# The expert rows of a mixture-of-experts layer: seven experts' rows added by GpSimd in the eighth expert, the eighth's brought to token order by a 0/1 product

## What was changed

The eighth expert's rows no longer go through DRAM. While the eighth expert runs, GpSimd gathers all picks (a pick of the eighth expert reads a row with a factor of 0), multiplies each by its factor and adds it to `xres`. After the eighth expert, a 0/1 matrix `place_T` (made by two PE transposes, copied by ScalarE) times `y_rows` in fp32 gives the rows in token order in four PSUM banks, VectorE adds them to `xres` with a gate, and the output is stored in four quarters. Outside the `If`, GpSimd gathers all rows once more at the end and waits for them; they are used only if the second pass ran.

```diff
@@ -209,14 +209,18 @@
         ("scores", [P, 2, 3 * P], F32), ("probsT", [P, 2, 3 * P], F32), ("sstat", [P, 2, 8], F32)])
 
     (rows_back, xeTh, xeTl, eTh, eTl, xe_nat, y_rows, place_m, esil, e_nat, route, top8, topi, posm,
-     slot_sum, slot_of_pick, flag) = area(0, [
+     slot_sum, slot_of_pick, flag, parts) = area(0, [
          ("rows_back", [P, NB, 2, D], F32), ("xeTh", [P, KD, P], F32R), ("xeTl", [P, KD, P], F32R),
          ("eTh", [P, ED // P, P], F32R), ("eTl", [P, ED // P, P], F32R), ("xe_nat", [P, D], F32), ("y_rows", [P, D], F32),
          ("place_m", [P, NB, P], F32),
          ("esil", [P, 2, TILE], F32), ("e_nat", [P, 2, TILE], F32),
          ("route", [P, 9, NB, NEXP], F32), ("top8", [P, NB, 8], F32), ("topi", [P, NB, 8], U32),
          ("posm", [P, NB, NEXP], F32), ("slot_sum", [P, 2 * NB], F32), ("slot_of_pick", [P, 2 * NB], U32),
-         ("flag", [P, 1], I32)])
+         ("flag", [P, 1], I32), ("parts", [P, 8, NB, NEXP], F32)])
+    parts_of = lambda k: parts[:, 5:7, :, k]
+    whole, last_pick = parts[:, 3:5, :, 6], parts[:, 1:3, :, NEXP - 1]
+    last_gate = lambda b: parts[:, 7, b, 0:1]
+    place_T = esil[:, 0, 0:SEQ]
     h2n = rows_back[:, :, 0, :]
     slot_rows = nc.dram_tensor("slot_rows", [NEXP * SEQ, D], F32).ap()
     ZERO_FILLS = 4
@@ -411,7 +415,10 @@
     mask_ready, placed, flag_ready, slots_ready = sem("mask_ready"), sem("placed"), sem("flag_ready"), sem("slots_ready")
     zero_row_ready, rows_written, rows_sent, xe_landed = (sem(s) for s in
                                                           ("zero_row_ready", "rows_written", "rows_sent", "xe_landed"))
-    y_made, y_complete = sem("y_made"), sem("y_complete")
+    y_made, y_half, y_complete = sem("y_made"), sem("y_half"), sem("y_complete")
+    parts_made, others_added, place_ready, place_full, place_copied, combined, over_added = (
+        sem(s) for s in ("parts_made", "others_added", "place_ready", "place_full", "place_copied", "combined", "over_added"))
+    X_FINAL = NB * (2 * DEPTH - 1) + 2 * NB
     rows_returned = [sem(f"rows_returned{i}") for i in range(2 * NB)]
 
     THIRDS = (("shift1", "scale1"), ("gate1", "shift2"), ("scale2", "gate2"))
@@ -1031,8 +1038,19 @@
             n.leave(NEXP)
 
         experts(0)
+        pe.wait_ge(place_ready, 1)
+        for b in range(NB):
+            last = pe.transpose(bank[3][:, b * P:(b + 1) * P], place_m[:, b, :], ident)
+        last.then_inc(place_full, 1)
+        pe.wait_ge(place_copied, 1)
+        for i in range(2):
+            pe.wait_ge((y_half, y_made)[i], NEXP)
+            for b in range(NB):
+                pe.matmul(bank[2 * i + b][:, :], place_T[:, b * P:(b + 1) * P], y_rows[:, i * TILE:(i + 1) * TILE],
+                          start=True, stop=True).then_inc(combined, 1)
         pe.wait_ge(flag_ready, 1)
         with pe.If(pe.value_load(flag[0:1, 0:1]) > P):
+            pe.wait_ge(x_ready, X_FINAL)
             experts(NEXP)
 
 
@@ -1375,9 +1393,14 @@
             n.leave(NEXP)
 
         experts(0)
+        act.wait_ge(place_full, 1)
+        act.activation(place_T, bank[3][:, 0:SEQ], ACT.Copy).then_inc(place_copied, 1)
         act.wait_ge(flag_ready, 1)
         with act.If(act.value_load(flag[0:1, 0:1]) > P):
+            act.wait_ge(x_ready, X_FINAL)
             experts(NEXP)
+            act.wait_ge(rows_written, 16 * (ZERO_FILLS + 2 * NEXP - 1))
+        act.activation(small[:, 8:9], small[:, 0:1], ACT.Copy).then_inc(y_complete, 1)
 
 
     @block.vector
@@ -1863,6 +1886,8 @@
             for i in range(2):
                 cut = slice(i * TILE, (i + 1) * TILE)
                 ins = dve.tensor_tensor(y_rows[:, cut], ybank[i][:, :], gates[:, 1, cut], ALU.mult)
+                if i == 0:
+                    ins.then_inc(y_half, 1)
             ins.then_inc(*n.made(y_made))
 
         def experts(base):
@@ -1902,25 +1927,28 @@
                 split_into(xeTh, xeTl, 4)
                 dve_split_moe(dve, at, 2 * MOE_CHUNKS - 1 + AHEAD)
                 dve.wait_ge(*used(at, 2 * MOE_CHUNKS - 1))
-                dve.wait_ge(rows_written, e * 16 + 16 * (ZERO_FILLS + base))
+                dve.wait_ge(rows_written, e * 16 + 16 * (ZERO_FILLS + max(base - 1, 0)))
                 y_out()
             n.leave(NEXP)
         experts(0)
+        dve.wait_ge(others_added, 1)
+        for i in range(2):
+            cut = slice(i * TILE, (i + 1) * TILE)
+            for b in range(NB):
+                dve.wait_ge(combined, 2 * i + b + 1)
+                dve.scalar_tensor_tensor(xres[:, b, cut], bank[2 * i + b][:, :], last_gate(b), xres[:, b, cut],
+                                         ALU.mult, ALU.add).then_inc(*n.made(x_ready))
         dve.wait_ge(flag_ready, 1)
         with dve.If(dve.value_load(flag[0:1, 0:1]) > P):
+            dve.wait_ge(x_ready, X_FINAL)
             experts(NEXP)
-            dve.wait_ge(rows_written, 16 * (ZERO_FILLS + 2 * NEXP))
-        dve.wait_ge(rows_written, 16 * (ZERO_FILLS + NEXP))
-        dve.tensor_copy(small[:, 8:9], small[:, 0:1]).then_inc(y_complete, 1)
-
-        for b in range(NB):
-            for i in range(2):
-                dve.wait_ge(rows_returned[2 * b + i], 16)
-                ins = dve.scalar_tensor_tensor(xres[:, b, :], rows_back[:, b, i, :], gap[:, b, 2 + i:3 + i], xres[:, b, :],
-                                               ALU.mult, ALU.add)
-                if i == 0:
-                    step(ins)
-            ins.then_inc(*n.made(x_ready))
+            for b in range(NB):
+                for i in range(2):
+                    dve.wait_ge(rows_returned[2 * b + i], 32)
+                    step(dve.scalar_tensor_tensor(xres[:, b, :], rows_back[:, b, i, :], parts_of(2)[:, i, b:b + 1],
+                                                  xres[:, b, :], ALU.mult, ALU.add))
+            dve.tensor_copy(small[:, 9:10], small[:, 0:1]).then_inc(over_added, 1)
+
 
 
     @block.gpsimd
@@ -2035,11 +2063,51 @@
         for b in range(NB):
             for i in range(2):
                 pool.indirect_dma_start(slot_rows, place(b, i), h2n[:, b, :], None).then_inc(rows_sent, 16)
-        pool.wait_ge(y_complete, 1)
+        def rows_home():
+            for b in range(NB):
+                for i in range(2):
+                    pool.indirect_dma_start(rows_back[:, b, i, :], None, slot_rows, place(b, i)).then_inc(
+                        rows_returned[2 * b + i], 16)
+
+        def settled(ins):
+            ins.then_inc(*n.made(pool_step))
+            pool.wait_ge(*n.last())
+
+        pool.wait_ge(y_made, 1)
+        gate = route[:, 6, :, 2:4].rearrange("p b i -> p i b")
+        settled(pool.tensor_scalar(parts[:, 0], posm[:, :, :], BIG + P, None, ALU.is_lt))
+        settled(pool.tensor_tensor(parts[:, 1:3], route[:, 3:5], parts[:, 0].unsqueeze(1).to_broadcast([P, 2, NB, NEXP]),
+                                   ALU.mult))
+        settled(pool.tensor_tensor(parts[:, 3:5, :, 0:4], parts[:, 1:3, :, 0:4], parts[:, 1:3, :, 4:8], ALU.add))
+        settled(pool.tensor_tensor(parts[:, 3:5, :, 4:6], parts[:, 3:5, :, 0:2], parts[:, 3:5, :, 2:4], ALU.add))
+        settled(pool.tensor_tensor(whole, parts[:, 3:5, :, 4], parts[:, 3:5, :, 5], ALU.add))
+        pool.tensor_tensor(parts_of(1), last_pick, gate, ALU.mult)
+        pool.tensor_tensor(parts_of(0), whole, last_pick, ALU.subtract)
+        settled(pool.tensor_tensor(parts_of(3), whole, gate, ALU.mult))
+        pool.tensor_tensor(parts_of(0), parts_of(0), gate, ALU.mult)
+        pool.tensor_tensor(parts[:, 7, :, 0], parts[:, 5, :, 1], parts[:, 6, :, 1], ALU.add)
+        settled(pool.tensor_tensor(parts_of(2), gate, parts_of(3), ALU.subtract))
+        for b in range(NB):
+            ins = pool.tensor_scalar(place_m[:, b, :], const("iota", 0, P), BIG, posm[:, b, NEXP - 1:NEXP], ALU.add,
+                                     ALU.is_equal)
+        ins.then_inc(place_ready, 1)
+        pool.wait_ge(rows_sent, 16 * 2 * NB)
+        pool.wait_ge(rows_written, 16 * (ZERO_FILLS + NEXP - 1))
+        rows_home()
         for b in range(NB):
             for i in range(2):
-                pool.indirect_dma_start(rows_back[:, b, i, :], None, slot_rows, place(b, i)).then_inc(
-                    rows_returned[2 * b + i], 16)
+                pool.wait_ge(rows_returned[2 * b + i], 16)
+                settled(pool.tensor_tensor(rows_back[:, b, i, :], rows_back[:, b, i, :],
+                                           parts_of(0)[:, i, b:b + 1].to_broadcast([P, D]), ALU.mult))
+                ins = pool.tensor_tensor(xres[:, b, :], xres[:, b, :], rows_back[:, b, i, :], ALU.add)
+                if i == 0:
+                    settled(ins)
+        ins.then_inc(others_added, 1)
+        pool.wait_ge(others_added, 1)
+        pool.wait_ge(y_complete, 1)
+        rows_home()
+        for back in rows_returned:
+            pool.wait_ge(back, 32)
 
 
     @block.sync
@@ -2103,16 +2171,20 @@
```

(16 more changed lines are left out.)

## What the kernel has to compute

```python
def moe_swiglu(h, router_w, w_in, w_out):      # h: 256 tokens x 1024
    logits = (xt @ router_w).astype(f32)
    top_logit, top_idx = lax.top_k(logits, 2)  # 2 of 8 experts for each token
    gates = jax.nn.softmax(top_logit, axis=-1)
    ...
    # each expert e, on the tokens that picked it:
    #   y = (silu(xb @ w_in[e] gate half) * (xb @ w_in[e] up half)) @ w_out[e]
    # each token: the sum of its two experts' rows, times their gates
x = x + gate2 * y                              # the kernel's output
```

## The kernel as it stood

| what | value |
|---|---|
| median of 3 runs | 1621.32 us (1613.68, 1621.32, 1624.93) |
| profiled execution, own time / span | 1619.72 / 1617.9 us |
| PE busy | 1526.1 us (94%) |
| VectorE busy | 1345.0 us (83%) |
| ScalarE busy | 1062.9 us (66%) |
| GpSimd busy | 81.7 us (5%) |
| HBM traffic | 503.76 MB, mean 311 GB/s |

### Profiler output for the unedited kernel

One profiled execution on the slowest core, in us unless ns is written; L12 is line 12 of the kernel. 1 busy time (PEld: TensorE's weight loads), 2 busy tenths in 40 slices (PEclk: granted clock), 3 DMA queues, 4 the chain that ended last, 5 costly groups with the idle time before them and its releaser, 6 DMA issues.

```text
span 1617.9 us, 21603 instructions
## 1 busy us (share of the span) xinstructions
PE 1526.1 (94%) x7506; PEld 1276.9 (79%) x7506; DVE 1345.0 (83%) x1438; ACT 1062.9 (66%) x1290; POOL 81.7 (5%) x85
## 2 busy tenths in 40 slices
PE   4899999999998697999999999999999999999995
PEld 3897878788887586788888888788888888888884
DVE  4797868968676656899999898998998998998996
ACT  1574654534434434878888778778778878788873
POOL 1003530000001201000000000000000000000000
PEclk9899999999998797999999999999999999999998
DMA  8674448978662219999999999999999999999995
GB/s 310 191 252 157 132 170 315 383 241 321 258 233 100 78 36 388 394 367 381 393 367 377 383 363 376 381 362 387 382 368 373 389 360 380 387 362 379 390 366 224
DMA packets 152902, 503.76 MB, mean 311 GB/s; under 512 B 9339, under 2 KB 23953, under 8 KB 146705
## 3 DMA queue, kind: packets, MB, share of 16 engines
q1 hardware_dynamic: 147056, 497.57, 82.3%
q0 software_dynamic: 1152, 4.19, 0.7%
q10 hardware_dynamic: 4640, 1.30, 0.3%
HBM read 487.31 MB, written 15.73 MB: 311 GB/s over the span
## 4 chain that ended last, share of the span: by engine, by line
issue 60%; PE 25%; DVE 7%; DMA 2%; ACT 2%; SPq 1%; POOL 0%; POOLq 0%; DVEq 0%; ACTq 0%
PE bank L645 17%; DVE wlo L488 2%; DMA slot_rows<-zero_row 2%; PE bank L718 1%; DVE conv L1537 1%; PE bank L624 1%; DVE acc L504 1%; PE bank L756 1%; PE bank L787 1%; PE bank L563 1%; PE bank L613 1%; SPq L2086 1%; ACT whi L473 0%; DVE hT L1444 0%; DMA rows_back<-slot_rows,slot_of_pick 0%
## 5 line engine op out<-in xcount | busy, mean ns | idle before, releaser
L527 DVE TENSOR_TENSOR wlo<-double,whi 128x1024 fp32r<-128x1024 f32 x451 | 530.5, 1220 | 45.8 <-ACT whi L518 38.0
L518 ACT ACTIVATE whi<-double 128x1024 fp32r<-128x1024 f32 x451 | 462.4, 1058 | 103.8 <-PE bank L645 45.0
L645 PE MATMUL bank<-whi,xeTh 128*128 128x512 f32 x896 | 293.7, 397 | 6.1 <-DVE wlo L527 6.1
L527 DVE TENSOR_TENSOR wlo<-more_raw,whi 128x1024 fp32r<-128x1024 f32 x224 | 265.7, 1220 | 33.0 <-ACT whi L518 27.0
L645 PE MATMUL bank<-wlo,xeTh 128*128 128x512 f32 x896 | 287.2, 390 | 0.0
L645 PE MATMUL bank<-whi,xeTl 128*128 128x512 f32 x896 | 287.0, 390 | 0.0
L518 ACT ACTIVATE whi<-more_raw 128x1024 fp32r<-128x1024 f32 x224 | 232.3, 1060 | 53.0 <-PE bank L645 29.7
L645 PEld LDWEIGHTS bank<-whi,xeTh 128*128 128x128 f32 x896 | 164.2, 188 | 45.7 <-DVE wlo L527 14.9
L645 PEld LDWEIGHTS bank<-whi,xeTl 128*128 128x128 f32 x896 | 168.2, 188 | 36.1
L645 PEld LDWEIGHTS bank<-wlo,xeTh 128*128 128x128 f32 x896 | 168.2, 188 | 35.4
L645 PE MATMUL bank<-whi,eTh 128*128 128x512 f32 x448 | 140.5, 395 | 0.0
(11 more groups left out here) (366 smaller groups left out, 2062.3 us busy)
## 6 DMA issues: line engine op xcount, KB each, us to landing
double<-in_moe_w_in_dram SPq DMA_DIRECT2D x81, 2048.0 KB, 10.0
more_raw<-in_moe_w_in_dram SPq DMA_DIRECT2D x32, 2048.0 KB, 9.9
double<-in_moe_w_out_dram SPq DMA_DIRECT2D x32, 2048.0 KB, 10.2
more_raw<-in_moe_w_out_dram SPq DMA_DIRECT2D x24, 2048.0 KB, 10.5
raw<-in_ada_w_dram SPq DMA_DIRECT2D x31, 1024.0 KB, 6.8
raw<-in_ssd_w_in_dram SPq DMA_DIRECT2D x14, 1024.0 KB, 5.3
raw_ffn<-in_ada_w_dram SPq DMA_DIRECT2D x13, 1024.0 KB, 6.9
raw_ffn<-in_ffn_w_in_dram SPq DMA_DIRECT2D x12, 1024.0 KB, 8.0
```

Source lines behind the costliest of these rows:

```text
L518: act.activation(whi[:, p % SPLIT_SLOTS, :], moe_raw(j), ACT.Copy).then_inc(hi_ready, 1)
L527: dve.tensor_tensor(wlo[:, p % SPLIT_SLOTS, :], moe_raw(j), whi[:, p % SPLIT_SLOTS, :].bitcast(F32), ALU.subtract).then_inc(lo_ready, 1)
L645: last = pe.matmul(view, xx, ww[:, kk * width + c0:kk * width + c1], start=(k == 0 and i == 0), stop=(k == ktot - 1 and i == 2))
```

## Forecast, written ahead of the run

VectorE's splits, nearly full, bound the expert loop and GpSimd's last gather the end; gain 8 us in the tail, loss 5 in the eighth expert, 3 to 4 off 1621.3: 1617.5 us, between 1608 and 1627.

## On the chip

Change in run time: +0.63%.

The changed kernel is slower: 1630.82 us (median of 18 runs, 1626.25 to 1638.93) against 1621.32 us before; ratio 1.0063, 95% interval 1.0048 to 1.0077, which is 10 us. The profiled execution took a span of 1629.8 us against 1617.9.

The account below looks back on a forecast made before the run.

Parts of the forecast that it names:

- a tail 8 us shorter: After the eighth expert: dropping its DRAM round trip moves the end from 1617.9 to about 1610 us, gaining 8.
- VectorE is nearly full in the expert loop, and TensorE cannot catch up: Expert loop: PE takes a piece every 1.39 us, VectorE needs 3.50 us for three splits; lost time stays lost.
- GpSimd's arithmetic slows the splits, and costs 5 us: Eighth expert: 20 splits where PE would take 26; 8 to 9 us, less 2 absorbed and GpSimd's waits, put at 5.
- The 1.84: Time in us per split beside GpSimd's arithmetic, from two splits taking 3.68 us in the kernel before.
- The last addition 3.6 us after y_rows is done: Tail: four fp32 products of 0.6 to 0.9 us and four 0.65 us additions, partly overlapped, end at about 1603.5 us.
- GpSimd's second gather sets the new end, 10 us after y_rows: Tail: starts near 1600.3 us; four issues 1.25 us apart and a 5.6 us landing end at 1609.7, about 1610.
- its 36 us: Eighth expert: GpSimd's eight 128x1024 operations, counted as sixteen 128x512 ones of 2.27 us each.
- The prediction's own way to a slower kernel: Eighth expert: contention through all GpSimd work costs 14 us or more, loads issued late, end near 1628; no own chance.

## Afterwards

### Why the prediction was wrong

The kernel got slower by 10 us (ratio 1.0063, 1.0048 to 1.0077), and the main cause is shown: GpSimd's eight 128x1024 multiplications and additions in the eighth expert stop VectorE's splits of weights (the subtractions that make `wlo`), on which TensorE waits. That expert took 132.2 us instead of 119.2. With the arithmetic alone kept (no gather there) it took 132.5 us, with the gather alone 124.1, with neither 119.1. The end of the kernel gave back only 2.1 us of this.

The prediction was 1617.5 us between 1608 and 1627: a tail 8 us shorter against 5 us lost to contention. The profiles have 2.1 against 13.0, and 1.1 us more before the eighth expert. Two terms were mis-sized: the loss by 8.0 us and the gain by 5.9. Each alone would have turned the forecast to the slower side (8 less 13.0, or 2.1 less 5). Point by point:

- *VectorE is nearly full in the expert loop, and TensorE cannot catch up.* Right. Splits took 4.62 us for four, 1.155 each, where TensorE takes a piece in 1.36 us (the prediction had 1.39, and 1.17 for a split), and what was lost in the eighth expert stayed lost to the end.
- *GpSimd's arithmetic slows the splits, and costs 5 us.* That they collide was right; the size is the larger of the two steps that failed. The prediction took 1.84 us for a split beside GpSimd, worked out 8 to 9 us from it and then took that down to 5 without a row. The 1.84 is a mean over two splits of which the first met only the last 0.4 us of a GpSimd operation (rows below). In the changed kernel GpSimd's work lasted 24 us and not 36, but a split beside it took up to 3.4 us, and eight operations let eight splits through. The rows show exclusion and not a slower rate: each split beside GpSimd ended 1.08 to 1.09 us after GpSimd's operation did. That operation's own time without its waiting for a split was 2.24 us for an addition (1506.06 to 1508.30) and 1.75 us for a multiplication (1503.23 to 1504.98), together 4 x 3.99 = 16 us that VectorE lost. In the 24 us of this work TensorE would have taken 17.6 pieces, for which VectorE needs 20.3 us at 1.155 each, so it had 3.6 us to spare: an estimate of 12.4 us, for 13.2 measured against the kernel with neither. It leaves out VectorE's other work and the splits that were ahead, so part of the agreement may be luck. Sixteen GpSimd copies in place of gather and arithmetic give the same: 30.74 us for sixteen is 1.92 each, of which 1.08 was a split's, so 0.84 x 16 = 13.4 us lost less 4.6 to spare, an estimate of 8.8 us for 8.4 measured.
- *What collides.* GpSimd's reading of SBUF: with 24 memsets in place of gather and arithmetic, 24.3 us of writing alone, the eighth expert stayed at 119.4 us, and the one-input copies raised it to 127.5. On VectorE's side the splits, with two inputs in SBUF, were stopped; the product with one input in PSUM kept its 0.64 us per half while GpSimd added. The Trainium skill, SBUF — State Buffer, § Who interferes with whom, states this rule: a VectorE instruction with two SBUF inputs contends with a GpSimd instruction that reads SBUF, not with one that only writes. The traces agree, by the times just given. The same page of the Trainium skill, § Summary: rules for kernel authors, says that the second of the two to issue "fully blocks" until the first has finished. The traces agree: a split that began 2.31 us before the end of GpSimd's addition ended 1.09 us after it. The Trainium skill, GPSIMD Engine Reference, § 3.1 Elementwise — side-by-side cycle accounting, has 4497 ns for an fp32 addition of 2048 elements, and half of it is an estimate of 2.25 us for 1024. The trace has 2.24.
- *The gather in the eighth expert.* The prediction gave it no price. With the arithmetic left out it cost 5.1 us (124.13 against 119.06). It brings 2.1 MB through DMA engines that already move 403 to 410 GB/s there without it, and a weight load came so late that ScalarE waited 5.1 us. TensorE waited 3.4 us for splits, and after that its granted clock was 0.76 and 0.75 in two stretches of 3 and 4 us, which is 3.4 us at 1.2 GHz and an estimated 1.7 us of loss. Beside the arithmetic the gather cost nothing more (132.2 us with it, 132.5 without, the clock at 1.00 in both). That VectorE was behind with its splits anyway is the likely reason, and is not shown by itself.
- *The last addition 3.6 us after y_rows is done.* Nearly right: 4.0 us (1613.99 to 1618.00). The four fp32 products took 3.67 us, 0.92 each, where 0.6 to 0.9 was put.
- *GpSimd's second gather sets the new end, 10 us after y_rows.* Right in what ends the kernel, wrong in size, and this is the second step that failed: it was 15.8 us, so the end got 2.1 us shorter and not 8. ScalarE signalled 2.65 us after its last copy, at 1615.08, so the first gather was issued 2.07 us after y_rows and not 0.35; issue to landing took 8.3 us instead of 5.6 beside the quarter stores; and 1.7 us more passed to the end of the span. With that gather and its waits left out, the time from the start of y_rows to the end fell from 17.1 to 9.4 us and the kernel to 1624.2 us. Nothing in this execution reads those rows.

The turns could be read in the kernel before, around 532 us, from single rows:

```profile
531.82 1.48 DVE L488 TENSOR_TENSOR wlo<-raw,whi 128x1024 fp32r<-128x1024 f32 x1 [3.85 <-ACT whi L473]
532.18 2.25 POOL L2009 TENSOR_TENSOR rot<-q_nat,trig 128x512 f32<-128x512 f32 x1
533.22 2.28 DVE L488 TENSOR_TENSOR wlo<-raw,whi 128x1024 fp32r<-128x1024 f32 x1
```

A GpSimd operation had run to 532.22, and the first split ended 1.08 us later, at 533.30; the next GpSimd operation ended at 534.43, and the second split 1.07 us later. So one GpSimd operation lets one split through, in 2.27 us. By the prediction's own sum, sixteen splits would pass in its 36 us and not 20, where TensorE would take 26 pieces, and ten pieces of 1.39 us are an estimate of 14 us.

The prediction's own way to a slower kernel (contention through all of GpSimd's work, 14 us or more, 1628 us) named the right cause at about the right size, but still counted on the 8 us of gain. It got no chance of its own, and the upper bound of 1627 shut it out. Its reason was in part another: that late splits make loads late did happen (the DMA share fell to 0.20 in the four us from 1522), but TensorE was full in that stretch.

### What to carry to other kernels

Work moved to an idle GpSimd can cost VectorE its whole running time, if it reads SBUF while VectorE works with two SBUF inputs; count GpSimd's own time, subtract only what VectorE has to spare, and look for stages where VectorE reads PSUM or waits. A transfer placed under a stage whose DMA engines are full is not free: here 2.1 MB cost 5.1 us, part of it through TensorE's clock after a pause. A gather and a wait kept for a branch that is not taken are part of the end of the kernel. With them left out it took 1624.2 us instead of 1630.8; moving them inside the branch is the obvious next step, and was not run.

### What the runs showed of the hardware

- A stop is for whole instructions and goes in turns: eight GpSimd operations let one split through each, so 128x1024 splits of 1.2 us took up to 3.4 us, and 128x1024 additions of 2.24 us took 3.24.
- GpSimd's 24 memsets of 128x1024 (1.01 us each) cost the splits nothing; its 16 copies of the same size (1.92 us each with the waiting) cost the kernel's eighth expert 8.4 us.
- Gathers of 512 KB each, 5.6 us from issue to landing when alone, took 8.3 us beside the four 256 KB stores, which took 4.1 us instead of 2.5.
- After TensorE had been idle for 2.9 of 5 us, its granted clock was 0.76 and 0.75 in the next 3 and 4 us. In the changed kernel, where it waited up to 1.7 us at a time, nine times over, the clock stayed at 1.00.
